# Constant products at the norms, and three prepared weight pieces at the feed-forward openings, in a three-layer transformer kernel

## The chip, the cores and the metric

One Trainium2 chip; the kernel runs on one core of it. The metric is device time in microseconds (us), from launch to end of the program. The engines are TensorE (PE; its weight loads are shown apart as PEld), VectorE (DVE), ScalarE (ACT), GpSimd (POOL) and SyncE (SP), which issues the DMAs. Each engine takes its instructions in the order in which they are written; semaphores order them among each other.

## The reference, cut to what matters

Three transformer layers work on one sequence of 256 tokens of width 1024, in float32. Every layer has a mixer and a feed-forward part, each behind a norm with modulation, each added back through a gate:

```
mod = silu(c) @ w_ada + b_ada                 # shift, scale, gate, six of 1024
h = rms_norm(x) * (1 + scale) + shift
x = x + gate1 * mixer(h)                      # layer 1: gated delta rule and short convolution
h = rms_norm(x) * (1 + scale2) + shift2       # layer 2: gated linear attention (GLA, 4 heads)
x = x + gate2 * swiglu(h)                     # layer 3: latent attention (MLA, 8 heads)

rms_norm(x) = x / sqrt(mean(x*x) + eps) * w
swiglu(h) = (silu(h @ w_gate) * (h @ w_up)) @ w_out      # hidden width 2816
```

Behind layer 1 there is one more norm with modulation, whose result is the `x` of layer 2; behind layer 3 a last norm.

## The kernel before, in words

**Layout.** `x`, `h` and all activations lie transposed: 8 blocks of 128 features by 256 tokens (`KB` = 8). A weight piece is a 1024 x 128 part of a weight matrix, 512 KB, and gives one output block of 128 features: 8 matmuls with 256 columns.

**Split products.** The mixers' input products and the feed-forward parts are computed with numbers split in two: ACT rounds a piece (`high`, L1256) from `w_raw` into `w_high`, DVE puts the rest into `w_low` (`low`, L1714). The activations are split the same way, `h_parts[.., 0, ..]` by ACT (L1445) and `h_parts[.., 1, ..]` by DVE (`h_low`, L1730). `split_product` (L736 to L738) issues three matmuls per block: high x high, high x low, low x high, so 24 per piece. The other products (output projections, L722 and L790; norm sums, L708) are plain float32, which the trace shows as two records per matmul.

**Slots.** One ring of 18 slots of 4 KB per partition holds the weights. Slots 0 to 3 are `w_raw`, 4 to 7 `w_high`, 8 to 11 `w_low`; 12 to 15 hold `h1_parts`, the split activations of the first two mixers, 16 and 17 are free. Plain float32 weights use any of them. `Stream` and `SplitStream` keep, per slot, the number of the last block that uses it (`slot_user`); SP waits for that number on `gemm_done` before it loads.

**Norms.** Norm n is a chain over the engines. DVE squares the new `x` blocks into `sq`, TensorE multiplies them by `ones` and sums (`norm_sum`, L708, into bank 6), ACT makes `rstd` with a logarithm and an exponential (L1236, L1238), and then block by block: DVE scales (`hT`, L2040), ACT shifts and rounds (`h_parts`, L1445), DVE makes the low part (`h_low`, L1730). TensorE's first product of the next stage waits for the first low part. Norms 1, 4 and 6 stand ahead of the three feed-forward parts. Norms 2 and 3 follow each other between layers 1 and 2 (norm 2 on `xT` itself, L1735 and L1243, then squares on ACT, L1496, sums of norm 3). Norm 5 stands ahead of MLA's latent projection (L1112), norm 7 ahead of the last transposes (L1224). Of each norm's eight sums the first six are issued earlier, in the midst of the last products; the last two wait for the last blocks.

**Feed-forward part** (`ffn` on every engine). The up products run in 11 loop bodies of four pieces (gate, up, gate, up for two hidden blocks), through banks 0 and 1 in turns. ACT empties the banks (`copy_out`, L1248, silu on every second one), DVE multiplies the pairs (L2059), and the result is split again into `act_parts`. Meanwhile ACT and DVE split the pieces of the next body, and DVE computes modulation vectors (`units`, L1689 and L1692). At the opening, ACT rounds piece 0 when all earlier products are done, just before the norm, and pieces 1 and 2 behind the fourth and the eighth `h_parts` block; piece 3 follows in the first loop body. DVE's `low` of piece 0 stands in front of the scaling, those of 1 and 2 behind the last `h_low`. TensorE takes piece 0 block by block as `h_low` comes, then pieces 1, 2 and 3. The down products run in four bodies of eight partial pieces.

**Around the openings.** Layer 1's output projection (`st_o1`, `out_blocks` on ACT, `add_blocks` on DVE) goes through two banks, one block after another. GLA's (`st_o2`) is interleaved with the last head's chain (`head2(H2, False, True)`): six of eight weight blocks per output block are multiplied as cover, the last two when the last head is done. In this chain DVE computes the attention rows (L2157 to L2166), then one modulation row (`ada_bias`, L1708), then copies states (L2173, L2179), which TensorE waits for (L1069, L1077); ACT squares the head's output (L1568). MLA's projection (`st_o3`) runs its first six blocks beside the softmax of the last pair of heads.

Of the kernel before, what the change touches and what calls it, by code (L numbers as in the profile page):

```python
# [66 lines left out]
class SplitStream:  # L67
# [7 lines left out]
    def __init__(self, n, per, slots=SLOTS):  # L75
        self.n, self.per, self.slots = n, per, slots
        self.block0, self.piece0 = Stream.blocks, SplitStream.pieces
        Stream.blocks += n * per
        SplitStream.pieces += n * per
        self.end = Stream.blocks  # L80
        self.free = [Stream.slot_user.get(s, 0) for s in range(slots)]
        self.fill0 = [Stream.slots_filled.get(s, 0) for s in range(slots)]
        for s in range(slots):
            Stream.slots_filled[s] = self.fill0[s] + n * per // slots
        for s in range(self.RINGS):
            if s % self.SLOTS < slots:
                Stream.slot_user[s] = self.end
# [14 lines left out]
def program(nc, a, out):  # L102
    x, c1, c2, pos = a["x"], a["c"], a["c_2"], a["positions_2"]
    SEQ, D = x.shape[1:]
    KB = D // P
# [25 lines left out]
    with ctx:  # L131
# [213 lines left out]
        st_o2 = Stream(1, KB, [3, 7, 11, 16, 17, 0, 1, 2])  # L345
# [6 lines left out]
        st_o3 = Stream(1, KB, SplitStream.SLOTS)  # L352
# [321 lines left out]
        def _(pe):  # L674
# [26 lines left out]

            def norm_sum(n, fs=range(KB)):

                for f in fs:
                    if f == 0:
                        pe.wait_ge(S("norm_free"), n + 1)
                    pe.wait_ge(S("norm_sq"), KB * n + f + 1)
                    mm = pe.matmul(bank[6][:, 0:T], ones[:, :], sq[:, f, :], start=f == 0, stop=f == KB - 1)  # L708
                    if f == KB - 1:
                        mm.then_inc(S("norm_sum"), 1)  # L710
# [31 lines left out]
            def ffn(n, st_f, st_d, mac, n_up, n_down):  # L742
# [11 lines left out]
                for i in range(2):  # L754
                    hidden(i)
# [340 lines left out]
            for j in range(KB):  # L1096
                if j >= 6:
                    norm_sum(4, range(3 * (j - 6), 3 * (j - 5)))
                for k in range(KB - DV2, KB):
                    out_part(st_o2, OUT2, j, k, big)  # L1100
            norm_sum(4, range(KB - 2, KB))

            ffn(4, st_f2, st_d2, MAC_FFN2, 5, 3)

# [103 lines left out]
            for j in range(KB):  # L1208
                if j >= 6:
                    norm_sum(6, range(3 * (j - 6), 3 * (j - 5)))  # L1210
                for k in range(H3 - 2, H3):
                    out_part(st_o3, OUT3, j, k, big)
            norm_sum(6, range(KB - 2, KB))
            ffn(6, st_f3, st_d3, MAC_FFN3, 2, 0)

# [13 lines left out]
        def _(act):  # L1229
# [20 lines left out]
            def high(st, i, j, parts):  # L1250
# [3 lines left out]
                if st is not st_h1 or not (isinstance(i, int) and i == 0 and j < st.slots):  # L1254
# [162 lines left out]
            def out_blocks(st, sem, base, per, gate):  # L1417
# [18 lines left out]
            out_blocks(st_o1, "o_added", 0, 4, 2)  # L1436
            def ffn(n, st_f, st_d, shift_sec):

                act.wait_ge(S("gemm_done"), st_f.block0)
                high(st_f, 0, 0, IN_PARTS)  # L1440
                norm(n)
                for f in range(KB):
# [3 lines left out]
                    if f % 4 == 3:  # L1446
                        high(st_f, 0, f // 4 + 1, IN_PARTS)
# [3 lines left out]
                def hidden(i, last=False):  # L1451
                    for j in range(4):
                        act.wait_ge(S("ffn_free"), first + 2 * i + j // 2 + 1)
                        copy_out(st_f, i, j, evac[:, j, :], 2, func=ACT.Silu if j % 2 == 0 else ACT.Copy)
                        if j < 1:
                            high(st_f, i, j + 3, IN_PARTS)
# [4 lines left out]
                        if j % 2:  # L1461

                            dst = act_parts[:, 2 * i + j // 2, 0, :] if last else act_parts[:, bass.ds(2 * i + j // 2, 1), 0, :]
# [3 lines left out]
                with act.Fori(0, st_f.n - 1) as i:  # L1467
# [73 lines left out]
            def head2(i, gemm, chain, last=False):  # L1541
# [24 lines left out]
                copies(5)  # L1566
                act.wait_ge(S("o2_done"), n)
# [91 lines left out]
            softmax(st_h3.n - 1)  # L1659
            attended(st_h3.n - 1)  # L1660
# [10 lines left out]
        def _(dve):  # L1671
# [308 lines left out]
            def add_blocks(st, per, sem, first):  # L1980

                for f in range(KB):
# [3 lines left out]
                    dve.tensor_tensor(sq[:, f, :], xT[:, f, :], xT[:, f, :], ALU.mult).then_inc(S("norm_sq"), 1)  # L1986

# [48 lines left out]
            def ffn(n, st_f, st_d, units):  # L2036
                low(st_f, 0, 0, IN_PARTS)
# [7 lines left out]
                for j in (1, 2):  # L2045
                    low(st_f, 0, j, IN_PARTS)
# [35 lines left out]
            add_blocks(st_o1, 4, "o_added", 4)  # L2082
# [34 lines left out]
            def head2(i, gemm=True, last=False):  # L2117
# [52 lines left out]
                if not gemm:  # L2170
                    ada_bias(SUM_GLA, 0, A_FFN2 - A_GLA, A_GLA + MOD_UNIT)
# [87 lines left out]
            softmax(st_h3.n - 1)  # L2259
            ada3(3)  # L2260
# [25 lines left out]
```

## Time and profile before

| | us |
|---|---|
| median of 3 runs | 1507.33 |
| lowest, highest | 1505.99, 1510.02 |
| the profiled execution's own time | 1511.6 |
| its span, first to last instruction | 1509.8 |
| TensorE busy in the span | 1407.4 (93%) |
| DVE, ACT busy | 868.9, 643.5 |
| mean granted TensorE clock | 0.95 |

The profile is of one execution. Times in rows are microseconds from the span's start; a matmul's record lasts longer than its share of the engine, since matmuls are pipelined and the ends are modelled. The granted clock is a share of full speed: 1.00 is 2.4 GHz and 0.50 is 1.2 GHz. What an engine waited for is inferred from semaphores: the name behind "<-" released it.

### The profile page before, as it was taken

Reading aid. Unit: us, or ns where it says so; the run is one execution under the profiler, and the core shown is the slowest. Engines: PE = TensorE matmul, PEld = TensorE weight load, DVE = VectorE, ACT = ScalarE, POOL = GpSimd, SP = SyncE. Lnnn points to the kernel's source line nnn. Section 1 sums busy time; section 2 is a strip of 40 time slices with the busy share of each in tenths; the row PEclk is TensorE's granted clock in tenths of the full one; section 3 lists DMA queues with packets and bytes.
Section 4 is the critical chain, followed back from the end, with each engine's and each line's share of the span. In section 5 each row is a group of like instructions: output and inputs, shape, how many; then the busy total and the mean of one; then the engine's idle time right before and its main releaser. Section 6 shows DMA issues by size and latency. Waiting matters only on the chain.

```text
span 1509.8 us, 26627 instructions
## 1 busy us (share of the span) xinstructions
PE 1407.4 (93%) x9985; PEld 1279.6 (85%) x9985; DVE 868.9 (58%) x1643; ACT 643.5 (43%) x1171; POOL 14.9 (1%) x81
## 2 busy tenths in 40 slices
PE   5999999999999899999799888999997999899997
PEld 2988889988888799999577776999994778799996
DVE  0576666766522477767455535777764332775553
ACT  3455544555331344444554424545433231554542
POOL 3000000000000000000000000000000000000000
PEclk8899999999999899999799998999998898899998
DMA  8655535545591178879376713888794182376562
GB/s 297 184 155 153 158 103 173 163 145 167 142 263 56 29 237 262 265 239 293 86 237 195 209 43 105 246 271 260 233 317 150 59 224 84 102 235 179 163 185 84
DMA packets 400020, 270.01 MB, mean 179 GB/s; under 512 B 9914, under 2 KB 357424, under 8 KB 399936
## 3 DMA queue, kind: packets, MB, share of 16 engines
q1 hardware_dynamic: 399936, 268.83, 60.1%
q8 instruction: 60, 0.98, 0.3%
q14 instruction: 24, 0.20, 0.0%
HBM read 267.75 MB, written 1.05 MB: 178 GB/s over the span
## 4 chain that ended last, share of the span: by engine, by line
PE 84%; DVE 7%; ACT 4%; issue 2%; DMA 2%; SPq 1%; DVEq 0%; ACTq 0%
PE bank L736 18%; PE bank L737 17%; PE bank L738 17%; PE bank L722 6%; PE bank L790 4%; PE bank L708 2%; PE bank L693 2%; PE bank L1112 1%; DMA big<-in_w_ada 1%; PE bank L915 1%; PE bank L687 1%; PE bank L916 1%; PE bank L908 1%; PE bank L1144 1%; DVE w_low L1714 1%
## 5 line engine op out<-in xcount | busy, mean ns | idle before, releaser
L736 PE MATMUL bank<-h_parts,w_high 128*128 128x256 f32 x1824 | 552.3, 303 | 16.7 <-DVE h_parts L1730 15.0
L737 PE MATMUL bank<-h_parts,w_high 128*128 128x256 f32 x1824 | 525.0, 288 | 0.0
L738 PE MATMUL bank<-h_parts,w_low 128*128 128x256 f32 x1824 | 524.4, 287 | 0.0
L1714 DVE TENSOR_TENSOR w_low<-w_raw,w_high 128x1024 fp32r<-128x1024 f32 (+2 forms) x324 | 361.8, 1123 | 108.8 <-ACT w_high L1256 97.2
L736 PEld LDWEIGHTS bank<-h_parts,w_high 128*128 128x128 f32 x1824 | 357.9, 196 | 34.6 <-issue 25.5
L737 PEld LDWEIGHTS bank<-h_parts,w_high 128*128 128x128 f32 x1824 | 359.7, 197 | 3.6 <-issue 3.4
L738 PEld LDWEIGHTS bank<-h_parts,w_low 128*128 128x128 f32 x1824 | 358.8, 197 | 0.0
L1256 ACT ACTIVATE w_high<-w_raw 128x1024 fp32r<-128x1024 f32 (+2 forms) x324 | 313.0, 973 | 67.2 <-DMA w_raw<-in_w_ffn_out 17.9
L736 PE MATMUL bank<-act_parts,w_high 128*128 128x256 f32 x528 | 150.1, 284 | 0.0
L738 PE MATMUL bank<-act_parts,w_low 128*128 128x256 f32 x528 | 148.6, 281 | 0.0
L737 PE MATMUL bank<-act_parts,w_high 128*128 128x256 f32 x528 | 148.6, 281 | 0.0
L1248 ACT ACTIVATE evac<-bank 128x256 f32<-128x256 f32 x140 | 53.9, 385 | 221.4 <-PE bank L738 195.2
L736 PEld LDWEIGHTS bank<-act_parts,w_high 128*128 128x128 f32 x528 | 99.4, 188 | 0.5
L737 PEld LDWEIGHTS bank<-act_parts,w_high 128*128 128x128 f32 x528 | 99.4, 188 | 0.1
L738 PEld LDWEIGHTS bank<-act_parts,w_low 128*128 128x128 f32 x528 | 99.4, 188 | 0.0
L1692 DVE SCALAR_TENSOR_TENSOR ada_acc<-ada_w,cact,ada_acc 128x512 f32<-128x512 f32 x126 | 94.2, 748 | 1.7
L790 PE MATMUL bank<-big,ring 128*128 128x256 f32 x256 | 64.4, 411 | 5.3 <-DVE big L2192 5.3
L790 PEld LDWEIGHTS bank<-big,ring 128*128 128x128 f32 x256 | 52.4, 208 | 15.4 <-DVE big L2192 6.1
L722 PE MATMUL bank<-big,ring 128*128 128x256 f32 x256 | 60.3, 388 | 0.9 <-DVE big L1832 0.7
L1927 DVE TENSOR_TENSOR scratch<-scratch,bank 128x512 f32<-128x512 f32 x40 | 27.6, 690 | 53.5 <-PE bank L916 53.5
L1386 ACT ACTIVATE scratch<-bank 128x256 f32<-128x256 f32 x40 | 15.5, 387 | 98.4 <-PE bank L908 98.4
L722 PEld LDWEIGHTS bank<-big,ring 128*128 128x128 f32 x256 | 48.7, 195 | 9.1 <-issue 1.5
(345 smaller groups left out, 1580.9 us busy)
## 6 DMA issues: line engine op xcount, KB each, us to landing
ada_w<-in_ada_w SPq DMA_DIRECT2D x48, 1024.0 KB, 6.2
w_raw<-in_ffn_w_in SPq DMA_DIRECT2D x88, 512.0 KB, 4.0
w_raw<-in_w_in SPq DMA_DIRECT2D x72, 512.0 KB, 3.8
w_raw<-in_w_ffn_in SPq DMA_DIRECT2D x44, 512.0 KB, 4.0
ada_w<-in_w_ada SPq DMA_DIRECT2D x16, 1024.0 KB, 7.6
w_raw<-in_gla_w_in SPq DMA_DIRECT2D x24, 512.0 KB, 6.4
w_raw<-in_ffn_w_out SPq DMA_DIRECT2D x32, 384.0 KB, 4.1
w_raw<-in_ffn_w_out SPq DMA_DIRECT2D x32, 320.0 KB, 3.6
```

Of the source, the lines that this page charges most:

```text
L693: mm = pe.matmul(ADA_BANK[row_of(k), :], cact[:, c0 + k, row:row + 32], w[:, k % 4, :], start=first and h == 0, stop=h == 1, skip_group_ch ...
L708: mm = pe.matmul(bank[6][:, 0:T], ones[:, :], sq[:, f, :], start=f == 0, stop=f == KB - 1)
L722: mm = pe.matmul(acc[:, 0:T], w[:, k, :], rhs[:, k, :], start=k == 0, stop=k == kb - 1)
L736: pe.matmul(acc[:, 0:T], hi[:, n, :], x_parts[:, k, 0, :], start=k == 0, stop=False)
L737: pe.matmul(acc[:, 0:T], hi[:, n, :], x_parts[:, k, 1, :], start=False, stop=False)
L738: mm = pe.matmul(acc[:, 0:T], lo[:, n, :], x_parts[:, k, 0, :], start=False, stop=k == kb - 1)
L790: mm = pe.matmul(accs[j // 2][:, j % 2 * T:(j % 2 + 1) * T], slot(st.slots[j])[:, k, :], rhs[:, k, :], start=k == 0 and j % 2 == 0, stop=k ...
L1248: return act.activation(dst, bank[(j % nacc)][:, 0:T], func, scale=scale).then_inc(S("evacuated"), 1)
L1256: act.activation(w_high[:, s, 0:m], w_raw[:, s, 0:m], ACT.Copy).then_inc(S("rounded"), 1)
L1692: dve.scalar_tensor_tensor(acc[:, :], w, c, acc[:, :], ALU.mult, ALU.add).then_inc(S("ada_mac"), 1)
L1714: dve.tensor_tensor(w_low[:, s, 0:m], w_raw[:, s, 0:m], w_high[:, s, 0:m].bitcast(F32), ALU.subtract)\
L1927: dve.tensor_tensor(flat, flat, bank[4][:, :], ALU.subtract).then_inc(S("inv"), 1)
```

## The change

Two things are done.

TensorE gets `fill(n)`: n products of `ones` (128 x 128, float32) with 512 columns of `halves`, a mask, into bank 5, whose result nobody reads. They wait for no semaphore. One stands ahead of the last two sums of norms 1, 2, 4, 5, 6 and 7. Behind the sums come three for norms 1, 4 and 6 (ahead of the feed-forward), five for norm 2 (ahead of the sums of norm 3) and three behind norm 3, five for norm 5 (ahead of the latent projection) and four for norm 7 (ahead of the last transposes).

Pieces 0 to 2 of every feed-forward part are split earlier. For the first part ACT and DVE do it within the output projection, after blocks 1, 3 and 5; for the second within the chain of GLA's last head, for the third within that of MLA's last pair. Piece 3 is rounded right behind `rstd`. TensorE then opens with the three pieces block by block, nine matmuls per `h_low` block into banks 0 to 2, and takes piece 3 into bank 3. The first loop body on ACT is written out for that. So that the slots are free early, the output weights of GLA go to slots 12 to 14 instead of 0 to 2, and those of MLA to 12 to 17, 7 and 11 instead of 4 to 11. ACT now waits for the last user of a piece's own slots (`parts_free`), not for all earlier products.

```diff
@@ SplitStream.__init__
+        self.parts_free = [max(Stream.slot_user.get(self.SLOTS + s, 0), Stream.slot_user.get(2 * self.SLOTS + s, 0)) for s in range(slots)]
@@ program
-        st_o2 = Stream(1, KB, [3, 7, 11, 16, 17, 0, 1, 2])
+        st_o2 = Stream(1, KB, [3, 7, 11, 16, 17, 12, 13, 14])
-        st_o3 = Stream(1, KB, SplitStream.SLOTS)
+        st_o3 = Stream(1, KB, [12, 13, 14, 15, 16, 17, 7, 11])
@@ tensor
+            def fill(n):
+                for _ in range(n):
+                    pe.matmul(bank[5][:, :], ones[:, :], halves.rearrange("p l c -> p (l c)")[:, 0:512], start=True, stop=True)
@@ tensor: ffn
-                for i in range(2):
-                    hidden(i)
+                pe.wait_ge(S("evacuated"), st_f.block0 + 3)
+                for k in range(KB):
+                    for j in range(3):
+                        split_product(st_f, 0, j, bank[j], h_parts, IN_PARTS[0], KB, ready=("h_low", parts_made) if j == 0 else None, part=[k])
+                split_product(st_f, 0, 3, bank[3], h_parts, IN_PARTS[0], KB)
+                hidden(1)
...
+                fill(1)
                 norm_sum(n + 1, range(KB - 2, KB))
@@ tensor: order of the stages (norm 1; norms 4 and 6 likewise, with fill(5) and fill(4) behind their ffn)
+            fill(1)
             norm_sum(1, range(KB - 2, KB))
+            fill(3)
             ffn(1, st_f1, st_d1, MAC_FFN1, 5, 3)
+            fill(5)
             norm_sum(3)
+            fill(3)
@@ scalar: high
-                if st is not st_h1 or not (isinstance(i, int) and i == 0 and j < st.slots):
+                if isinstance(i, int) and i == 0 and j < st.slots:
+                    if st in (st_f1, st_f2, st_f3):
+                        act.wait_ge(S("gemm_done"), st.parts_free[j])
+                    elif st is not st_h1:
+                        act.wait_ge(S("gemm_done"), st.block0)
+                else:
                     act.wait_ge(S("gemm_done"), st.done(i, j) - st.slots)
@@ scalar: out_blocks (DVE's add_blocks likewise, with low)
+                    if j % 2 and j < 6:
+                        high(st_f, 0, j // 2, IN_PARTS)
@@ scalar: ffn
-                act.wait_ge(S("gemm_done"), st_f.block0)
-                high(st_f, 0, 0, IN_PARTS)
                 norm(n)
+                high(st_f, 0, 3, IN_PARTS)
                 for f in range(KB):
...
-                    if f % 4 == 3:
-                        high(st_f, 0, f // 4 + 1, IN_PARTS)
...
-                with act.Fori(0, st_f.n - 1) as i:
+                hidden(0)
+                with act.Fori(1, st_f.n - 1) as i:
@@ scalar: head2, behind the copy of kd_tok
+                if not gemm:
+                    for j in range(3):
+                        high(st_f2, 0, j, IN_PARTS)
@@ scalar: between softmax and attended of the last pair (DVE likewise, with low, ahead of ada3(3))
+            for j in range(3):
+                high(st_f3, 0, j, IN_PARTS)
@@ vector: ffn
-                low(st_f, 0, 0, IN_PARTS)
                 norm_scale(n, *norm_cols(n))
...
-                for j in (1, 2):
-                    low(st_f, 0, j, IN_PARTS)
@@ vector: head2, behind the attention rows
                 if not gemm:
+                    for j in range(3):
+                        low(st_f2, 0, j, IN_PARTS)
                     ada_bias(SUM_GLA, 0, A_FFN2 - A_GLA, A_GLA + MOD_UNIT)
```

## Rows read from the trace of the kernel before

**Rows 1.** The page, part 4: shares of the chain that ended last.
```profile
PE 84%; DVE 7%; ACT 4%; issue 2%; DMA 2%; SPq 1%; DVEq 0%; ACTq 0%
```

**Rows 2.** TensorE's waits: line, releaser, us in total, times, longest.
```profile
PE bank L736 <- DVE h_parts L1730: 15.0, 8, 3.3
...
PE bank L1112 <- ACT hT L1243: 5.0, 1, 5.0
```

**Rows 3.** Windows: length, busy us (instructions) per engine, then clock, DMA share, GB/s.
```profile
514.60:518.00 3.40, 0.70 (x2) 0.30 (x2) 2.71 (x6) 1.98 (x5) 0.00 (x0) 1.00 0.14 37
518.00:528.30 10.30, 9.42 (x37) 8.57 (x38) 8.95 (x17) 7.54 (x12) 0.00 (x0) 0.51 0.30 88
...
740.00:746.60 6.60, 6.34 (x24) 5.68 (x24) 6.42 (x16) 4.64 (x11) 0.00 (x0) 0.50 0.01 2
927.90:937.90 10.00, 6.81 (x26) 5.77 (x25) 8.58 (x20) 7.43 (x13) 0.00 (x0) 0.50 0.41 111
1139.40:1146.10 6.70, 4.20 (x7) 2.38 (x8) 6.34 (x14) 2.45 (x7) 0.00 (x0) 0.50 0.09 20
1293.00:1306.60 13.60, 10.59 (x43) 9.73 (x44) 10.47 (x21) 9.00 (x15) 0.00 (x0) 0.50 0.34 97
1501.60:1505.80 4.20, 3.77 (x16) 2.99 (x16) 0.36 (x1) 1.79 (x3) 0.00 (x0) 0.50 0.07 30
...
350.00:360.00 10.00, 9.07 (x66) 6.59 (x59) 3.33 (x9) 4.48 (x8) 0.00 (x0) 1.00 0.09 27
```

**Rows 4.** Timeline around norm 1: start, us, instruction, [idle before <- releaser].
```profile
507.25 2.75 PE L708 MATMUL bank<-big,ones 128*128 128x256 f32 x12
...
515.00 0.70 PE L708 MATMUL bank<-big,ones 128*128 128x256 f32 x2 [1.11 <-DVE big L1986]
...
518.46 0.55 PE L736 MATMUL bank<-h_parts,w_high 128*128 128x256 f32 x1 [2.75 <-DVE h_parts L1730]
...
518.62 0.48 DVE L1730 SCALAR_TENSOR_TENSOR h_parts<-hT,mod,h_parts 128x256 fp32r<-128x256 f32 x1
...
519.41 0.48 DVE L1730 SCALAR_TENSOR_TENSOR h_parts<-hT,mod,h_parts 128x256 fp32r<-128x256 f32 x1
```

**Rows 5.** Timeline of ACT, evictions of piece 3 in the feed-forward loops.
```profile
535.65 0.39 ACT L1248 ACTIVATE evac<-bank 128x256 f32<-128x256 f32 x1 [1.55 <-PE bank L738]
...
547.17 0.39 ACT L1248 ACTIVATE evac<-bank 128x256 f32<-128x256 f32 x1 [1.55 <-PE bank L738]
...
946.81 0.39 ACT L1248 ACTIVATE evac<-bank 128x256 f32<-128x256 f32 x1 [1.55 <-PE bank L738]
...
1313.27 0.39 ACT L1248 ACTIVATE evac<-bank 128x256 f32<-128x256 f32 x1 [1.55 <-PE bank L738]
```

**Rows 6.** Timeline of TensorE, first matmuls of the second and third openings.
```profile
930.85 0.55 PE L736 MATMUL bank<-h_parts,w_high 128*128 128x256 f32 x1 [2.77 <-DVE h_parts L1730]
...
1295.59 0.55 PE L736 MATMUL bank<-h_parts,w_high 128*128 128x256 f32 x1 [2.77 <-DVE h_parts L1730]
```

**Rows 7.** Timeline around norm 3.
```profile
731.10 6.41 PE L708 MATMUL bank<-big,ones 128*128 128x256 f32 x16 [5.33 <-ACT big L1496]
733.00 1.98 ACT L1256 ACTIVATE w_high<-w_raw 128x1024 fp32r<-128x1024 f32 x2
737.54 0.47 ACT L1236 ACTIVATE lnb<-bank,eps_col 128x256 f32<-128x256 f32 x1 [2.56 <-PE bank L708]
```

**Rows 8.** Timeline of the last GLA head; last, two of DVE's subtractions at norm 3.
```profile
896.41 1.93 DVE L2166 TENSOR_TENSOR scratch<-scratch 128x128 f32<-128x128 f32 x6
900.53 0.20 DVE L1708 TENSOR_TENSOR mod<-bank,bias_cols 128x24 f32<-128x24 f32 x1 [2.19 <-PE bank L679]
...
901.63 0.70 PE L1069 MATMUL bank<-scratch 64*128 64x256 f32 x2 [1.13 <-DVE scratch L2179]
...
908.19 0.60 ACT L1568 ACTIVATE scratch<-bank 128x512 f32<-128x512 f32 x1 [19.58 <-PE bank L1080]
...
745.45 2.35 DVE L1714 TENSOR_TENSOR w_low<-w_raw,w_high 128x1024 fp32r<-128x1024 f32 x2
```

More of the change, by code:

```diff
@@ L1100, in _ @@
                     out_part(st_o2, OUT2, j, k, big)
+            fill(1)
             norm_sum(4, range(KB - 2, KB))
+            fill(3)
             ffn(4, st_f2, st_d2, MAC_FFN2, 5, 3)
+            fill(5)
             pe.wait_ge(S("h_ready"), 6 * KB)
@@ L1212, in _ @@
                     out_part(st_o3, OUT3, j, k, big)
+            fill(1)
             norm_sum(6, range(KB - 2, KB))
+            fill(3)
             ffn(6, st_f3, st_d3, MAC_FFN3, 2, 0)
+            fill(4)
             pe.wait_ge(S("h_scaled"), 8 * KB + 1)
@@ L1415, in _, with out_blocks @@
             head1(H1, False)
-            def out_blocks(st, sem, base, per, gate):
+            def out_blocks(st, sem, base, per, gate, st_f):
                 for j in range(KB):
@@ L1435, in _ @@
                 copy_out(st_pa, 0, j, evac[:, j % 2, :], 2)
-            out_blocks(st_o1, "o_added", 0, 4, 2)
+            out_blocks(st_o1, "o_added", 0, 4, 2, st_f1)
             def ffn(n, st_f, st_d, shift_sec):
-                act.wait_ge(S("gemm_done"), st_f.block0)
-                high(st_f, 0, 0, IN_PARTS)
                 norm(n)
+                high(st_f, 0, 3, IN_PARTS)
                 for f in range(KB):
@@ L1453, in hidden @@
                         act.wait_ge(S("ffn_free"), first + 2 * i + j // 2 + 1)
-                        copy_out(st_f, i, j, evac[:, j, :], 2, func=ACT.Silu if j % 2 == 0 else ACT.Copy)
+                        copy_out(st_f, i, j, evac[:, j, :], 4 if isinstance(i, int) and i == 0 else 2, func=ACT.Silu if j % 2 == 0 else ACT.Copy)
                         if j < 1:
-                            high(st_f, i, j + 3, IN_PARTS)
+                            if not (isinstance(i, int) and i == 0):
+                                high(st_f, i, j + 3, IN_PARTS)
                         elif not last:
@@ L1461, in hidden @@
                         if j % 2:
-                            dst = act_parts[:, 2 * i + j // 2, 0, :] if last else act_parts[:, bass.ds(2 * i + j // 2, 1), 0, :]
+                            dst = act_parts[:, 2 * i + j // 2, 0, :] if isinstance(i, int) else act_parts[:, bass.ds(2 * i + j // 2, 1), 0, :]
                             act.wait_ge(S("ffn_act"), first + 2 * i + j // 2 + 1)
                             act.activation(dst, evac[:, j - 1, :], ACT.Copy).then_inc(S("act_high"), 1)
-                with act.Fori(0, st_f.n - 1) as i:
+                hidden(0)
+                with act.Fori(1, st_f.n - 1) as i:
                     hidden(i)
@@ L1978, in norm_cols, with add_blocks @@
                 return vec_cols[:, w_col:w_col + KB], sc_col
-            def add_blocks(st, per, sem, first):
+            def add_blocks(st, per, sem, first, st_f):
                 for f in range(KB):
@@ L1986, in add_blocks @@
                     dve.tensor_tensor(sq[:, f, :], xT[:, f, :], xT[:, f, :], ALU.mult).then_inc(S("norm_sq"), 1)
+                    if f % 2 and f < 6:
+                        low(st_f, 0, f // 2, IN_PARTS)
             def add_down(st, first, units=None):
@@ L2080, in ffn @@
                 add_down(st_d, 2 + FFN_OF[n] * KB, units if units.down else None)
-            add_blocks(st_o1, 4, "o_added", 4)
+            add_blocks(st_o1, 4, "o_added", 4, st_f1)
             ffn(1, st_f1, st_d1, Units(A_FFN1, 5, 3, 4, MAC_FFN1, SUM_FFN1))
@@ L2259, in _ @@
             softmax(st_h3.n - 1)
+            for j in range(3):
+                low(st_f3, 0, j, IN_PARTS)
             ada3(3)
```

## The prediction, made before the changed kernel was run

> **What bounds the kernel now.** I read the chain of waits first: 84% of the span is TensorE itself [rows 1], so a microsecond counts only where TensorE stands or runs slowly. The list of TensorE's waits comes second: its longest entry is the wait for `h_parts` at the openings of the normed stages, 15.0 us in 8 waits, and the latent projection after norm 5 waits 5.0 us once [rows 2]. Third come windows around each norm, for the granted clock [rows 3]. In 514.6 to 518 TensorE works 0.70 us of 3.4 and the clock still stands at 1.00; from 518 to 528.3 it is 0.51, and it is about as low for 10.0 us at the second feed-forward, 13.6 at the third, 6.7 after norm 5, 6.6 after norm 3 and 4.2 at the end. 0.50 is the level of 1.2 GHz, 1.00 that of 2.4. So each norm costs twice: an idle gap, then work at the low level. Outside these places the feed-forward is dense: ACT empties piece 3 of the first loop body at 535.65 and piece 3 of the second at 547.17 [rows 5], 11.52 us for four pieces of 24 matmuls, 0.12 us per matmul at the high level.
>
> **The three openings.** Before, piece 0 alone can use the first `h_low` blocks. DVE delivers one block in 0.79 us (518.62 to 519.41, [rows 4]), for which TensorE has three matmuls, and pieces 1 and 2 are only split after the chain. After, each block feeds nine matmuls, 9 x 0.12 = 1.08 us, more than the 0.79 us of the chain, so TensorE is the bound from the first block on. The four pieces then take 96 x 0.12 = 11.5 us at the high level. The start moves a little: ACT now rounds piece 3 (about 1.0 us, 1.98 for two, [rows 7]) between `rstd` and the first `h_parts`, while DVE makes the first `hT` beside it. Bounds are 0 and 1.0; I take 0.4. With 0.2 us from the last matmul to the eviction, the eviction of piece 3 comes 12.1 us after the old first matmul:
> first: 518.46 + 12.1 = 530.6 against 535.65, gain 5.1;
> second: 930.85 + 12.1 = 942.95 against 946.81, gain 3.8;
> third: 1295.59 + 12.1 = 1307.7 against 1313.27, gain 5.5 [rows 4 to 6]. Sum 14.4.
> What is late next is the second loop body: its piece 0 needs an eviction pair, a rounding, a product and a subtraction (0.4 + 0.4 + 1.0 and 1.2 us after the three pieces end), some 3.0 us, against 2.9 us of piece 3. So 0 to 0.5 us per opening may come back; I take 0, since the next pieces have slack.
>
> **The multiplied constants.** One fill is a 512-column float32 product. Six 256-column products of the norm sum take 2.75 us [rows 4], 0.46 each, so a fill costs 0.92 us at the high level; at the low level eight take 6.41 us [rows 7], 0.80 each, a fill 1.6. They wait for nothing, and what stands behind them on TensorE is first the last norm sum, then the gated products. One fill goes in front of the last two norm sums, where TensorE idles 1.11 us [rows 4]; three (2.8 us) go into an idle stretch of 2.75 us that the opening's later start makes 3.1; five (4.6) go into the 5.33 us before the sums of norm 3 [rows 7] and the 5.0 us after norm 5 [rows 2]. So all fit, and cost 0 as long as the clock is high when they begin; too long by a tenth, they cost 0.3 each at most. They hold the clock if constants count as work like other products. No row shows a product of two constants; the norm sums, with `ones` as one operand, run at the high level's pace in the dense stretch at 507.25 [rows 4], and I take it so.
> The places other than the openings:
> Norm 3: eight sums at 0.43 to 0.46 instead of 0.80, gain 2.9. But ACT rounds two pieces from 733.00 to 734.98 and only then can start the logarithm, before at 737.54 [rows 7]: gain 2.5 on the chain. The next opening, of the GLA stage, stays three matmuls per block, so TensorE is idle half of the time, and it waits again before the low-rank product. I expect the clock to fall there after all. Bounds of that loss: 0, and half of the 6.6 us for which the level was low there [rows 3]; I take the middle, 1.7. Net 0.8.
> Norm 5: 4.20 us of the latent projection's work run at the low level [rows 3]; half of it, 2.1.
> Norm 7: the last transposes, 3.77 us at the low level [rows 3], would gain 1.9 if nothing followed, but each bank waits for an ACT copy; bounds 0 and 1.9, I take 1.0.
>
> **Work moved ahead of the norms.** Three roundings (3.1 us ACT) and three subtractions go into the output projection (first), the last GLA head (second) and the last attention pair (third). In the first, ACT and DVE have one eviction and two sums per block of sixteen passes and wait for TensorE in between: 0; without that cover it would be 1.0 per piece. In the second, ACT has an idle stretch of 19.58 us [rows 8]: 0, if the pieces have landed. DVE does not: its last attention sum ends at 898.34, three subtractions (1.18 each, 2.35 for two) last until 901.85, and the modulation row and the state copies that stood at 900.53 come 1.3 us later. TensorE waits for just these states at 901.63, already 1.13 us idle [rows 8], and the whole chain to the head's output follows. Cost 1.3; bounds 0 (if later waits swallow it) and 3.5. In the third neither result is wanted until TensorE has done the output products of six heads: 0. The DMAs: slots 12 to 14 now hold the output weights of GLA, so SP loads the three pieces right after them, when the last GLA product frees both, and not behind the output products; for the third the output weights of MLA go to slots long free. The number of loads stays, and none is issued behind a later wait than before: 0. TensorE's wait for all older evictions ahead of an opening, and the first loop body written out on ACT, add nothing that ends late.
>
> **Sum.** 14.4 + 0.8 + 2.1 + 1.0 - 1.3 = 17.0 us. The profiled execution took 1511.6 us (span 1509.8, 1.8 around it), so it would be 1494.6. The median of the runs shown is 1507.33, 4.3 below that execution; I take the difference over: 1490.3.
>
> **A rule weighed.** Over 350 to 360 the mixer's products are broken every few matmuls by matmuls into other banks, and the clock stays at 1.00 [rows 3]. The Trainium skill, "TensorE: Matmul & The Clock Gate", section "A second HAM failure mode: psum-queue depth-cycling", says that cycling through PSUM banks makes short idles between groups of matmuls, and the clock swings. It speaks against the new opening, which changes its bank every three matmuls; by the trace the sum stays 17.0 us, by the rule it becomes rival 3.
>
> **Rivals.**
> 1. The fills don't hold the clock, and only the interleaving is left. For it: the level fell without full idleness, after 0.70 us of work in 3.4 [rows 3]. Against it: a fill leaves under a microsecond of each gap. The three openings would run low for about 6 us each (before, 10.0 to 13.6 us with TensorE partly waiting), 3 us lost each, 9.0. The other places gain nothing: 14.4 - 9.0 - 1.3 = 4.1, time 1503.2.
> 2. Slower: the fills, ungated and in order, find the clock already low, last 1.6 us each and stand in front of ready work. Three then take 4.8 us and overrun the openings by 1.4, 1.0 and 1.0; five take 8.0 and overrun by 2.4 (norm 3) and 2.8 (norm 5), the three behind norm 3 by 2.0, four at the end by 1.9: 12.5. Against rival 1's gain of 4.1 that is 8.4 lost: 1515.7. It decides from the point at which the clock falls before the first of them begins; the row of 514.6 to 518, at 1.00 until 518, speaks against it.
> 3. Slower too: the banks' cycling keeps the openings low. At the ratio 0.80 to 0.46 a matmul takes 0.21 us, 96 of them 20.2, 8.7 more per opening, 26 in all: 17.0 - 26 = -9, time 1516.3.
> 4. More than forecast: the clock also holds behind norm 3 (1.7), the DVE delay is swallowed by later waits (1.3), and the attention pairs, where the level falls and rises on small matmuls, come out better by some 2 us: 1485.
>
> **How the numbers follow.** Forecast 0.64, its own range 1485 to 1496 (the tail's 3.5, the starts, the end). Rival 1 0.14, rival 2 0.05, rival 3 0.04, rival 4 0.13. 0.3%, 4.5 us, is about what a measurement of this kernel tells from no change; it puts the line at 1502.8, which cuts rival 1 in half. Faster: 0.64 + 0.13 + 0.07 = 0.84; same 0.07; slower 0.09. The range takes in rival 4 and half of rival 1: 1481 to 1502.
>
> **What would show it.** In the changed profile the windows behind norms 1, 4 and 6 stand at 1.00; fills end before the first `h_parts` arrives; the wait for `h_parts` falls from 15.0 us to under 10; piece 3 is emptied about 12 us after the first matmul of each opening; the eight sums of norm 3 last about 3.5 us; DVE's state copies in the last GLA head stand some 1.3 us later relative to its attention sums. The prediction is wrong if the clock reads 0.50 for more than a few microseconds in an opening, if TensorE waits at the second loop body, or if fills are the last to end in front of a gated product.

## The result: 7.7 us faster, less than half of the forecast

| | before | changed |
|---|---|---|
| median of 5 runs each, one set | 1507.33 us | 1499.62 us |
| lowest, highest | 1505.99, 1510.02 | 1497.99, 1500.73 |
| the profiled execution's own time | 1511.6 | 1499.62 |
| its mean granted clock | 0.950 | 0.971 |

The ratio is 0.9943, with a 95% interval of 0.9927 to 0.9960: faster, by 6 to 11 us. The side is right and the time lies in the range, but the forecast was 1490. Between the two profiled executions 11.9 us were gained. The table follows the lead of the changed kernel from mark to mark (the same instruction in both traces); the forecast's terms stand beside it.

| stretch, up to | before, after (us) | gained here | forecast |
|---|---|---|---|
| layer 1's mixer, last sums of norm 1 | 515.00, 511.47 | +3.5 | none |
| opening 1, piece 3 emptied | 535.65, 526.98 | +5.1 | +5.1 |
| feed-forward 1, last sums of norm 2 | 725.07, 720.43 | **-4.0** | 0 |
| norms 2 and 3, low-rank product | 748.26, 740.96 | +2.7 | +2.5 |
| GLA, last sums of norm 4 | 926.49, 922.54 | -3.4 | -1.3, clock -1.7 |
| opening 2, piece 3 emptied | 946.81, 938.85 | +4.0 | +3.8 |
| feed-forward 2 and norm 5, latent projection | 1141.90, 1136.28 | **-2.3** | 0 |
| MLA, last sums of norm 6 | 1291.33, 1284.07 | +1.6 | +2.1 (norm 5) |
| opening 3, piece 3 emptied | 1313.27, 1300.38 | +5.6 | +5.5 |
| feed-forward 3, last sums of norm 7 | 1497.02, 1486.31 | **-2.2** | 0 |
| end of the span | 1509.8, 1497.9 | +1.2 | +1.0 |

Openings and norms came out as worked out. The first row is chance, not the change: the mixer's instructions stay as they were until its output projection, and two other runs with the old mixer, e3 and e6 below, reach these sums 2.7 and 2.9 us earlier than the profiled execution of before. What the forecast lacks are the three bold rows. The openings first, by windows of the changed kernel (columns as in [rows 3], which they answer): opening 1, opening 2, start of the latent projection, opening 3, last transposes.

```profile
514.80:527.20 12.40, 12.06 (x100) 12.10 (x101) 8.95 (x19) 7.96 (x15) 0.00 (x0) 1.00 0.16 44
...
926.90:939.00 12.10, 12.00 (x100) 12.03 (x101) 8.75 (x18) 7.72 (x14) 0.00 (x0) 1.00 0.15 43
1136.30:1143.00 6.70, 6.70 (x21) 4.05 (x22) 5.32 (x8) 0.58 (x2) 0.00 (x0) 1.00 0.43 146
1288.40:1300.60 12.20, 12.07 (x101) 12.10 (x101) 8.85 (x18) 7.78 (x14) 0.00 (x0) 1.00 0.15 43
1491.00:1495.50 4.50, 2.24 (x16) 1.69 (x16) 0.26 (x1) 2.17 (x4) 0.00 (x0) 1.00 0.33 131
```

All stand at 1.00, where [rows 3] have 0.50, and TensorE is busy throughout the openings. Only behind norm 3 the clock falls, from 742.0 to 745.5, as the forecast allowed: the low-rank product takes 5.31 us, against 3.63 in e1, where the clock stays up there. The latent projection takes 19.20 us instead of 21.31, the 2.1 of the forecast. The timeline of the changed kernel shows the fills (L706) inside their gaps: a last wait of 0.39 us remains behind the three of norm 1, 1.04 behind the five ahead of norm 3, whose sums last 3.69 us and not 6.41 [rows 7].

```profile
512.00 2.74 PE L706 MATMUL bank<-halves,ones 128*128 128x512 f32 x6
515.14 0.35 PE L742 MATMUL bank<-h_parts,w_high 128*128 128x256 f32 x1 [0.39 <-DVE h_parts L1762]
...
526.98 0.39 ACT L1269 ACTIVATE evac<-bank 128x256 f32<-128x256 f32 x1 [0.28 <-PE bank L744]
...
720.97 4.46 PE L706 MATMUL bank<-halves,ones 128*128 128x512 f32 x10
726.47 3.69 PE L714 MATMUL bank<-big,ones 128*128 128x256 f32 x16 [1.04 <-ACT big L1523]
```

The bold rows are found in the list of TensorE's waits. In the changed kernel (line, releaser, us in total, times, longest), the second and third entries:

```profile
PE bank L742 <- DVE w_low L1746: 6.6, 4, 2.2
PE bank L742 <- DVE h_parts L1762: 5.6, 10, 3.3
```

and in the kernel before the entry that answers to the first of them:

```profile
PE bank L736 <- DVE w_low L1714: 1.3, 4, 0.6
```

The wait for `h_parts` fell from 15.0 to 5.6 us [rows 2]; but a wait for `w_low` grew from 1.3 to 6.6. The timeline shows it where the up products of feed-forward 1 end:

```profile
646.61 0.84 ACT L1282 ACTIVATE w_high<-w_raw 128x768 fp32r<-128x768 f32 x1 [6.26 <-PE bank L744]
...
647.48 0.96 DVE L1746 TENSOR_TENSOR w_low<-w_raw,w_high 128x768 fp32r<-128x768 f32 x1 [6.67 <-ACT w_high L1282]
...
648.70 0.36 PE L742 MATMUL bank<-act_parts,w_high 128*128 128x256 f32 x1 [2.19 <-DVE w_low L1746]
```

ACT stands for 6.26 us until TensorE's last up product is done, rounds the first down piece, DVE subtracts, and TensorE has nothing for 2.19 us. The same rows stand at 1060.57 (2.19) and 1419.24 (1.99). Behind the first of them the clock falls too, the second window of the next pair:

```profile
646.00:650.00 4.00, 1.81 (x15) 1.64 (x14) 2.37 (x4) 3.05 (x6) 0.00 (x0) 0.98 0.09 24
650.00:654.00 4.00, 4.00 (x24) 4.00 (x23) 2.54 (x7) 3.17 (x4) 0.00 (x0) 0.59 0.87 247
```

In the diff it is one branch of `high`: for the first pieces of every stream that is neither an up stream nor the first mixer's, `act.wait_ge(S("gemm_done"), st.block0)` has taken the place of the wait for the last user of the piece's own slot. The down streams fall into it.

### The profile page after: what moved, and what is told of

It reads as the page before. It is cut to its first block, busy times and chain, and to the rows that moved or that the text cites. A ratio compares the mean times of both kernels' runs of the same rounds, so it can differ in the third digit from the quotient of the medians.

```text
span 1497.9 us, 26722 instructions
## 1 busy us (share of the span) xinstructions
PE 1414.2 (94%) x10049; PEld 1272.7 (85%) x10049; DVE 867.6 (58%) x1643; ACT 643.2 (43%) x1171; POOL 14.9 (1%) x81
## 4 chain that ended last, share of the span: by engine, by line
PE 84%; DVE 7%; ACT 4%; issue 2%; DMA 1%; SPq 1%; DVEq 0%; ACTq 0%
PE bank L742 18%; PE bank L743 17%; PE bank L744 17%; PE bank L728 6%; PE bank L801 4%; PE bank L694 2%; DMA big<-in_w_ada 1%; PE bank L714 1%; PE bank L1130 1%; PE bank L926 1%; PE bank L927 1%; PE bank L919 1%; PE bank L688 1%; DVE w_low L1746 1%; PE bank L1162 1%
## 5 line engine op out<-in xcount | busy, mean ns | idle before, releaser
L742 PE MATMUL bank<-h_parts,w_high 128*128 128x256 f32 x1824 | 541.8, 297 | 6.5 <-DVE h_parts L1762 5.6
L743 PE MATMUL bank<-h_parts,w_high 128*128 128x256 f32 x1824 | 518.2, 284 | 0.0
L744 PE MATMUL bank<-h_parts,w_low 128*128 128x256 f32 x1824 | 518.0, 284 | 0.0
L742 PEld LDWEIGHTS bank<-h_parts,w_high 128*128 128x128 f32 x1824 | 351.7, 193 | 24.1 <-issue 15.4
L743 PEld LDWEIGHTS bank<-h_parts,w_high 128*128 128x128 f32 x1824 | 352.2, 193 | 3.9 <-issue 3.6
L744 PEld LDWEIGHTS bank<-h_parts,w_low 128*128 128x128 f32 x1824 | 351.7, 193 | 0.0
L801 PEld LDWEIGHTS bank<-big,ring 128*128 128x128 f32 x256 | 54.5, 216 | 16.3 <-DVE big L2225 6.1
L1412 ACT ACTIVATE scratch<-bank 128x256 f32<-128x256 f32 x40 | 15.5, 387 | 98.5 <-PE bank L919 98.5
L1269 ACT ACTIVATE scratch<-bank 128x256 f32<-128x256 f32 x64 | 24.5, 382 | 72.1 <-PE bank L744 72.1
```

What stands on the lines that cost most here:

```text
L742: pe.matmul(acc[:, 0:T], hi[:, n, :], x_parts[:, k, 0, :], start=k == 0, stop=False)
L743: pe.matmul(acc[:, 0:T], hi[:, n, :], x_parts[:, k, 1, :], start=False, stop=False)
L744: mm = pe.matmul(acc[:, 0:T], lo[:, n, :], x_parts[:, k, 0, :], start=False, stop=k == kb - 1)
L801: mm = pe.matmul(accs[j // 2][:, j % 2 * T:(j % 2 + 1) * T], slot(st.slots[j])[:, k, :], rhs[:, k, :], start=k == 0 and j % 2 == 0, stop=k ...
L1269: return act.activation(dst, bank[(j % nacc)][:, 0:T], func, scale=scale).then_inc(S("evacuated"), 1)
L1412: act.activation(xs.rearrange("p a b -> p (a b)"), bank[3][:, 0:NT * P], ACT.Copy).then_inc(S("xs"), 1)
```

## The experiments

Medians are of 5 to 12 runs of the kernel and 11 to 28 of the kernel before on the same chip; single executions of one kernel lie up to 17 us apart, so each ratio has its interval. Kernels of different sets are best compared by their ratios to the kernel before: e1, e2, e3 and e4 are one set, e5 to e8 a second, e9 to e11 a third, e12 to e14 a fourth. Theory: the missed wait takes what the forecast lacks. Rivals: the forecast was made against an execution with an unlucky clock; or the fills or the openings give less than they seem to.

**The wait undone (e1).**

```diff
-                if isinstance(i, int) and i == 0 and j < st.slots:
-                    if st in (st_f1, st_f2, st_f3):
-                        act.wait_ge(S("gemm_done"), st.parts_free[j])
-                    elif st is not st_h1:
-                        act.wait_ge(S("gemm_done"), st.block0)
-                else:
+                if st in (st_f1, st_f2, st_f3) and isinstance(i, int) and i == 0 and j < st.slots:
+                    act.wait_ge(S("gemm_done"), st.parts_free[j])
+                elif st is not st_h1 or not (isinstance(i, int) and i == 0 and j < st.slots):
                     act.wait_ge(S("gemm_done"), st.done(i, j) - st.slots)
```

> The changed kernel, but ACT's rounding of the first pieces of the down product and of the GLA heads waits again only for the last user of its own slot, not for all products of the stream before. Theory (a missed branch): in the changed kernel ACT stands at the first down piece for 6.26 us, DVE behind it for 6.67, TensorE for 2.19 in each of three feed-forwards (6.6 us), and the clock falls behind the first of these stands. Taken away: 1499.6 - 6.6 = 1493.0, and 1.7 less if that clock comes back, 1491.3; the wait of the first down product falls from 2.2 us to under 0.7. Rival (the missing gain lies in the clock of the profiled execution of before, which was 4.3 us above its median, and the stand only replaces waits that come later): within 1 us of 1499.6.

1492.41 us against 1506.51; ratio 0.9896 (0.9866 to 0.9925). The entry in the list of waits is almost gone:

```profile
PE bank L742 <- DVE w_low L1743: 0.7, 2, 0.4
```

**The wait alone (e6)**, put into the kernel before for `st_d1` to `st_d3`.

```diff
-                if st is not st_h1 or not (isinstance(i, int) and i == 0 and j < st.slots):
+                if st in (st_d1, st_d2, st_d3) and isinstance(i, int) and i == 0 and j < st.slots:
+                    act.wait_ge(S("gemm_done"), st.block0)
+                elif st is not st_h1 or not (isinstance(i, int) and i == 0 and j < st.slots):
                     act.wait_ge(S("gemm_done"), st.done(i, j) - st.slots)
```

> The kernel before with one thing of the change alone: ACT rounds the first four pieces of each down product only when all up products are done. Theory (the missed term): TensorE stands 2.2 us at each of three down products, 6.6 in all, and the clock falls behind some of these stands, 1.7 us each time: 1506.5 + 6.6 to 11.7 = 1513 to 1518. Rival (what it delays is made up by slack in the first down pieces): 1506.5 within 2.

1518.38 us against 1509.63 in its set: 8.8 us slower, ratio 1.0068 (1.0046 to 1.0090). The rows of the changed kernel come back in the kernel before to 0.03 us:

```profile
652.41 0.84 ACT L1258 ACTIVATE w_high<-w_raw 128x768 fp32r<-128x768 f32 x1 [6.26 <-PE bank L738]
653.28 0.96 DVE L1716 TENSOR_TENSOR w_low<-w_raw,w_high 128x768 fp32r<-128x768 f32 x1 [6.67 <-ACT w_high L1258]
...
654.53 0.36 PE L736 MATMUL bank<-act_parts,w_high 128*128 128x256 f32 x1 [2.22 <-DVE w_low L1716]
```

The theory holds from both sides: the wait costs 7 to 9 us by the medians, 7 to 10 by the ratios.

**The changed kernel again (e5).** 

> The changed kernel once more, unaltered, beside the other three, as their anchor. Between the two measurements so far the wait at the down pieces was worth 7.2 us (1499.6 less 1492.4), against 6.6 to 8.3 expected. If chance in the clock's phases is all that stands between sets of runs: 1499.6 within 2.

1499.62 us once more, ratio 0.9938 (0.9918 to 0.9959). The kernel before moved more between sets (medians 1506.51 to 1509.63).

**What the openings owe to what (e2, e3, e4, e8).** e2 and e4 delete every `fill(...)` call, e2 from the changed kernel, e4 from e1. e3 adds the fills to the kernel before and nothing else. e8 is e1 with

```diff
-                for k in range(KB):
-                    for j in range(3):
-                        split_product(st_f, 0, j, bank[j], h_parts, IN_PARTS[0], KB, ready=("h_low", parts_made) if j == 0 else None, part=[k])
+                for j in range(3):
+                    split_product(st_f, 0, j, bank[j], h_parts, IN_PARTS[0], KB, ready=("h_low", parts_made) if j == 0 else None)
```

> The changed kernel without any product of constants; the three prepared pieces stay. Theory (the fills hold the clock): the three openings run low for some 6 us each, 3 us lost each, norm 3 loses 2.5, norm 5 2.1, norm 7 1.0: 1499.6 + 14.6 = 1514, the windows of the openings at 0.50. Rival (the openings, dense from their first block, raise the clock by themselves at once): 1499.6 + 5 or less, the openings at 0.50 for under 3 us each.

> The kernel before with the products of constants alone, at the same places and in the same numbers; no piece is prepared. If the fills carry the clock over the norms, but the old opening with its half-idle TensorE loses it again: norm 5 2.1, norm 7 1.0, norm 3 0.8, and up to 1 per opening: 1507.3 - 4 to 7 = 1500 to 1503. If the clock outlasts the old opening too (5 us of gaps of 0.4 us), each opening gains 2 to 3: 1507.3 - 11 = 1496. If fills do nothing for the clock: 1507.3 within 1.

> The changed kernel with ACT's old wait at the first down pieces and without any product of constants. If wait and fills are independent of each other, the wait is worth here what it is worth with the fills (6.6 to 8.3 us): the time of the kernel without fills less that, about 1506 to 1507. If the wait hurts only by the clock that falls behind it, it is worth under 3 us here, where the clock falls at many other places anyway.

> The changed kernel with ACT's old wait (1492.4), all pieces prepared and all fills in place, but the three prepared pieces are multiplied one after another instead of in turns per block; TensorE then has three matmuls per block of h_low. Theory (the density that the interleaving gives is what keeps the clock): piece 0 takes 8 x 0.79 = 6.3 us instead of its share, 3.3 us later at the high clock, and the clock falls in each opening as it does with fills and without prepared pieces: 3.3 to 5 per opening, 1492.4 + 10 to 15 = 1502 to 1507. Rival (preparation is the gain, interleaving only its form): the pieces prepared follow without a wait and the loss is 1 us or less per opening, under 1495.5. By the rule that cycling through banks lowers the clock it would gain.

| | median, us | ratio to before | openings 1, 2, 3: first matmul to emptying of piece 3 |
|---|---|---|---|
| before | 1506.51 | 1 | 17.2, 16.0, 17.7 |
| fills alone (e3) | 1504.24 | 0.9994 (0.9976 to 1.0011) | 16.6, 15.9, 15.9 |
| without fills (e2) | 1511.86 | 1.0033 (1.0017 to 1.0049) | 14.2, 13.1, 13.2 |
| e2 without the wait (e4) | 1498.06 | 0.9944 (0.9926 to 0.9962) | 14.5, 13.5, 13.2 |
| pieces one after another (e8) | 1500.77 | 0.9946 (0.9926 to 0.9966) | 14.7, 14.7, 14.7 |
| all of it (e1) | 1492.41 | 0.9896 (0.9866 to 0.9925) | 11.9, 11.8, 11.9 |

Summed over the three openings fills alone give 2.4 us (50.8 to 48.4), prepared and interleaved pieces alone 10.3 (to 40.5), both together 15.3 (to 35.5). e2's time is near its theory's 1514, but the openings lost 5.0 us (40.5 against 35.5) and not 9. e3 came out slower than all that its two theories gave (1496 to 1503); its interval leaves at most 3.6 us of gain. Without fills the clock is low at the start of each opening, here in windows of e2:

```profile
517.70:524.00 6.30, 6.24 (x32) 6.27 (x33) 6.12 (x14) 4.34 (x7) 0.00 (x0) 0.57 0.00 0
933.30:937.00 3.70, 3.64 (x20) 3.67 (x21) 3.70 (x10) 2.22 (x5) 0.00 (x0) 0.61 0.02 4
1298.30:1302.00 3.70, 3.65 (x19) 3.68 (x20) 3.70 (x10) 2.23 (x5) 0.00 (x0) 0.58 0.00 0
```

With fills alone the clock holds through openings 2 and 3, but TensorE waits in them (e3, 13.8 us of work in 15.9); the clock is worth little where TensorE isn't the bound:

```profile
926.60:942.50 15.90, 13.83 (x98) 12.25 (x99) 13.04 (x22) 10.31 (x17) 0.00 (x0) 1.00 0.49 139
1288.30:1304.20 15.90, 13.85 (x98) 12.25 (x99) 13.04 (x22) 10.31 (x16) 0.00 (x0) 1.00 0.49 142
```

Half of my reason for e8 was wrong: its clock did not fall (1.00 in all three windows below). The other half held: interleaving is worth 2.8 us per opening (14.7 against 11.9) by filling waits alone; by the medians of the two sets e8 is 8.4 us behind e1.

```profile
517.00:531.60 14.60, 13.58 (x98) 12.15 (x99) 10.54 (x20) 7.78 (x13) 0.00 (x0) 1.00 0.25 73
933.20:947.90 14.70, 13.68 (x99) 12.25 (x100) 10.59 (x20) 7.70 (x14) 0.00 (x0) 1.00 0.24 71
1293.90:1308.60 14.70, 13.68 (x99) 12.25 (x100) 10.59 (x20) 7.71 (x14) 0.00 (x0) 1.00 0.24 71
```

e4 missed both expectations: without fills the wait is worth 13.8 us, neither 6.6 to 8.3 nor under 3. In the profiles of e2 and e4, 7.0 us are the three stands and 3.1 low clock behind the second and third of them; the other 3.7 of the medians I can't place. The same gap shows in the fills: all of them together are worth 5.7 us between e4 and e1, but 12.2 between e2 and the changed kernel.

**DVE's order in the last GLA head (e7, e13).** Both move the three prepared subtractions behind the state copies, e7 in e1, e13 in the changed kernel.

```diff
-                    for j in range(3):
-                        low(st_f2, 0, j, IN_PARTS)
                     ada_bias(SUM_GLA, 0, A_FFN2 - A_GLA, A_GLA + MOD_UNIT)
...
+                if not gemm:
+                    for j in range(3):
+                        low(st_f2, 0, j, IN_PARTS)
```

> The changed kernel with ACT's old wait (1492.4), and DVE's three prepared subtractions in the last GLA head moved behind the state copies, ahead of which they stand in the change. Forecast term: TensorE's wait for these states falls from 2.3 us back to 1.1, 1.3 us gained: 1491.1; if the short low stretches of the clock behind it (895 to 913 in the trace) go with it, 1.7 each, up to 3.4 more: 1487.7. Rival (the subtractions, now later, delay the output of the head): the wait falls and the gain is given back within 10 us, 1492.4 within 0.7.

> The changed kernel (1499.6) with one edit: DVE's three prepared subtractions in the last GLA head stand behind the state copies; ACT's wait for all up products stays. If the order on DVE costs the 1.3 us of the forecast: 1498.3. If it costs what the two sets of runs suggest, 3.6: 1496.0. If that difference was chance: 1499.6 within 1.

TensorE's wait for the states was 2.26 us in the changed kernel (first row) and is 1.13 again in e7 (second fence), as before [rows 8].

```profile
894.58 0.70 PE L1084 MATMUL bank<-scratch 64*128 64x256 f32 x2 [2.26 <-DVE scratch L2212]
```

```profile
895.03 0.70 PE L1084 MATMUL bank<-scratch 64*128 64x256 f32 x2 [1.13 <-DVE scratch L2207]
```

The times don't settle the term: e7 1488.79, ratio 0.9860 (0.9836 to 0.9884), 3.6 us under e1 in another set; e13 1499.41, ratio 0.9943 (0.9925 to 0.9961), no change. 1.1 us at the wait is shown; its worth at the end is not, the medians put it between 0 and 3.6.

**Fills at the openings only (e9)**, e7 without the others. 

> The kernel with ACT's old wait and the state copies first (1488.8), with constants multiplied only at the three openings: those in front of the closing sums of norms 2, 5 and 7, ahead of and behind norm 3, behind norm 5 and at the end are gone. By the stages of the runs without any of them norm 3 loses 2.4 and the end 1.3; norm 5 loses the 2.1 of the forecast: 1494.6. If the norms' clock is off the path (chains on ACT and DVE hide it): 1488.8 within 1.5.

1495.45 us, ratio 0.9914 (0.9894 to 0.9933): 6.7 us more than e7, in another set. By this the norms' fills earn what the forecast gave them (3.9) or more; but e3, which has them all, gains at most 3.6 us, so what they are worth at the end by themselves stays open.

**More places (e10, e11), and e10's mistake mended (e12).** Both start from e7. e11 adds `fill(1)` ahead of the wait in `scores` of each attention pair. e10 adds fills in GLA (places in its expectation). e12 is e11 with e10's fills, the two per head moved from the wait ahead of the scores to the one ahead of the transposes of the decayed keys (`b` is the bank; the edit is shown against e10):

```diff
+                if gemm:
+                    fill(2, b=6)
                 pe.wait_ge(S("scaled2"), 15 * (n - 1) + 2)
...
-                fill(2, b=3)
                 pe.wait_ge(S("scaled2"), 15 * n)
```

> The same kernel (1488.8) with further products of constants in the GLA stage: a 128-column one behind each of the eight blocks of its opening and two of 512 columns ahead of the low-rank product (TensorE waits 0.3 there per block and 2.1), two ahead of the scores of each head (waits of up to 3.2), one ahead of the last state product (1.1), two ahead of the last head's output (2.7). Seven low stretches of 3.4 to 6.8 us stand in this stage in the trace. If they come from these gaps and TensorE bounds the stage, up to 1.7 us each return: 1488.8 - 3 to 10 = 1479 to 1486. Rival (the heads' chains on ACT and DVE bound it, and some fills overrun): 1488.8 - 1 to + 3.

> The same kernel (1488.8) with one 512-column product of constants ahead of the scores of each attention pair, where TensorE waits up to 1.5 us for ACT's copy. In the attention pairs the clock is low in five stretches of 7 to 10 us. If the gap is what drops it: half of 7 us back in most pairs, 1488.8 - 5 to 15 = 1474 to 1484. Rival (the many small products between the gaps drop it, whatever stands in the gap): 1488.8 within 2.

> The kernel with a product of constants ahead of each pair's scores (1477.1), and the further products of the GLA stage, but the two per head now ahead of the transposes of the decayed keys, where the trace shows the wait of 3.2 us, and not ahead of the scores, where TensorE came without waiting. Theory (a product of constants is free only inside a wait, and costs its whole length elsewhere): the 3.6 to 7 us that they cost are gone; the opening keeps 1.6 (low-rank product 3.63 instead of 5.18 us), the last head's output 1 to 2: 1477.1 - 2.5 to 6 = 1471 to 1474.6. Rival (in GLA, constants don't pay wherever they stand): 1477 or more.

> Once more the kernel with a product of constants ahead of each pair's scores, beside the one with the moved products of the GLA stage, as its anchor: 1477 within 2.

e10: 1494.74 us, 0.9908 (0.9890 to 0.9926), 6.0 slower than e7 and outside both expectations, though its profile's mean clock rose from 0.972 to 0.977. The two fills ahead of each head's scores stood in front of a wait that never lasted; behind them TensorE goes on at once, so their 1.88 us per head, 7.5 for four heads, are added:

```profile
886.79 1.88 PE L706 MATMUL bank<-halves,ones 128*128 128x512 f32 x4
888.50 1.45 PE L1074 MATMUL bank<-scratch 128*128 128x64 f32 x12
```

e11: 1477.09 us, 0.9798 (0.9777 to 0.9818), 11.7 faster than e7, in two sets. Windows over the attention pairs of the changed kernel, of e7 (four stretches) and of e11:

```profile
1160.00:1250.00 90.00, 82.08 (x380) 63.48 (x381) 34.51 (x118) 26.37 (x78) 0.00 (x0) 0.81 0.47 131
```

```profile
1168.00:1185.50 17.50, 15.60 (x65) 11.36 (x63) 10.58 (x28) 4.38 (x14) 0.00 (x0) 0.71 0.18 57
1185.50:1203.00 17.50, 15.72 (x96) 12.82 (x94) 6.00 (x26) 6.01 (x19) 0.00 (x0) 1.00 0.20 64
1203.00:1220.50 17.50, 15.72 (x96) 12.82 (x95) 6.00 (x26) 6.01 (x19) 0.00 (x0) 1.00 0.79 242
1220.50:1238.00 17.50, 15.72 (x74) 11.80 (x74) 5.60 (x25) 5.87 (x19) 0.00 (x0) 0.83 1.20 290
```

```profile
1165.00:1250.00 85.00, 82.00 (x445) 66.50 (x445) 35.29 (x110) 24.43 (x72) 0.00 (x0) 0.99 0.61 169
...
1180.09 1.02 PE L706 MATMUL bank<-halves,ones 128*128 128x512 f32 x2
1181.70 0.49 PE L1190 MATMUL bank<-scratch 128*128 128x128 f32 x2 [0.59 <-ACT scratch L1661]
...
1197.49 1.02 PE L706 MATMUL bank<-halves,ones 128*128 128x512 f32 x2
```

The clock goes from 0.81 to 0.99, and a pair takes 17.4 us (1180.09 to 1197.49) where the changed kernel has 20.6 (the same product at 1177.41 and 1198.00). In e7, from which e11 differs by this product alone, the clock is 0.87 over 90 us: two of its pairs run at 1.00 and take 17.4 us without any product of constants, the one before them takes 22.2. So the product makes regular what chance gave to some pairs. From the start of the latent projection to the last sums of norm 6 e7's profile takes 145.3 us, e11's and e14's 134.8.

e12: 1473.49 us, 0.9766 (0.9750 to 0.9782), beside e14 in its set at 1476.21, 0.9794 (0.9773 to 0.9816). The moved fills no longer cost; whether they gain is not shown: the 2.7 us lie within what these intervals leave open. e12 is the fastest kernel of this study, 26 us under the changed one.

## Why the prediction was wrong

- **Openings, 14.4.** Right to 0.3 us: 5.1, 4.0, 5.6. (The prediction's own three differences add up to 14.5.) TensorE is the bound from the first block, the start came 0.2 us later than the old one relative to the sums, and no time came back at the second loop body: piece 3 of it is emptied 11.46 us behind piece 3 of the first.
- **Fills.** They fit into their gaps, hold the clock, and cost nothing. Rivals 1 and 2 are out by the windows and by e2; both were priced wrongly too. Rival 1's 9.0 us for openings without fills measure 5.0 in e2. Rival 2's overruns don't follow from its rows: 4.8 us in a gap of 3.1 is 1.7, not 1.0 to 1.4, and 8.0 in gaps of 5.33 and 5.0 is 2.7 and 3.0. Rival 3 is out as well: three banks in turns ran at 1.00. The Trainium skill's rule on cycling through banks ("TensorE: Matmul & The Clock Gate", section "A second HAM failure mode: psum-queue depth-cycling") speaks of short idles between the groups of matmuls; here TensorE was busy for 12.06 of 12.40 us, so no run here tests it where such idles arise, and the change of bank alone did not lower the clock.
- **Norms 3, 5, 7: 0.8, 2.1, 1.0.** In the profiles each came as worked out: the chain of norm 3 gained 2.7 (forecast 2.5) and lost 1.7 behind it, the latent projection 2.1, the end 1.2. What they are worth together in the median stays open: e9 puts them at 6.7, with an interval that holds the forecast's 3.9, and e3 at less than 3.6.
- **The failed step** is the end of "Work moved ahead of the norms", where what is left is put at 0. The sentence that none "is issued behind a later wait than before: 0" speaks of the loads alone. ACT's changed wait is weighed nowhere: the description of the change says of it only what holds for the up pieces, for which the new wait is the earlier one, and the sum has no term for the feed-forward parts behind their openings. The `elif` below the up pieces' condition gives all other streams but the first mixer's a later wait. For GLA's first pieces it changes nothing (14.5 us from the sums of norm 3 to the low-rank product, in e1 too); for the down pieces ACT may not start while TensorE still multiplies the up pieces, and nothing covers rounding, subtraction and semaphores. It measures 6.4 us of standing TensorE in the profile, 7.2 by e1 and 8.8 by e6: 17.0 less 7.2 to 8.8 is 8.2 to 9.8, against 7.7 and 10.0 measured in the two sets. The stages tell why it varies: the three feed-forward parts between their openings and the next marks grew by 7.1 us in e5's profile, 8.5 in the changed kernel's and 10.2 in e6's, where the clock fell behind none, one and two of the three stands.
- **The 4.3 us between profile and median.** To take the 17.0 off the median was right, as the sums just given show; that the profiled execution would stay 4.3 above it was not. That execution was a slow one: its mean clock was 0.950, and the 73 others of the kernel before in the four later sets have 0.951 to 0.961. After the change profile and median agree (1499.62). So 11.9 us between the two profiles are more than the change is worth; 3.5 of them lie in the mixer ahead of norm 1. The openings from which the terms were sized did not depend on it: e6, with the old openings, has 17.2, 15.9 and 17.8 us, where the kernel before has 17.2, 16.0 and 17.7.
- **The last GLA head, -1.3.** The wait grew by 1.13 us, close to what was worked out; what it costs at the end stayed open (e7, e13).

## What to carry to other kernels

Read every branch of a changed condition with every caller: a wait that is loosened for the streams a change is about may be tightened for the others, and the price shows up stages away. A product of constants is worth its place only inside a wait that the trace shows on TensorE itself; one place further on it costs its whole length, and the mean clock rises all the same. The clock gains little where TensorE waits for others: fills alone moved the median by 2.3 us, within noise, dense work alone (e4) by 8.5, both (e1) by 14.1.

## What the runs showed of the hardware that I had not expected

- In the attention pairs, a single product of constants of 1.02 us per pair, in a gap of at most 1.5 us, kept the granted clock of the whole stretch at 0.99 (e11 and e14; 0.96 in e12), where the profiles looked at without it have 0.81 (the changed kernel) to 0.87 (e7). The gap was the longest in the 17 to 21 us of a pair.
- Once fills had carried the clock over the norm, it stayed at 1.00 through an opening in which TensorE had three matmuls per 0.79 us and waited in between (e8 in all three, e3 in two of three).
- Behind a stand of 2.2 us in the midst of dense products the clock fell in some executions and places and not in others: behind the first of three in the changed kernel, behind none in its second profile (e5), behind the second and third in e2, behind the first and third in e6.
